# Gated attention: turned probabilities copied ahead of the next weight roundings on ScalarE, and the gate's output computed ahead of the next softmax's scaling on VectorE

### Which function is being tuned?

```python
def memory_attention(q_mem, mem, mem_norm_g, w_mem_kv):
    ...
    s = jnp.einsum('bshd,bmhd->bhsm', q, kv[:, :, 0]).astype(jnp.float32) * MEM_DH ** -0.5
    p = jax.nn.softmax(s, axis=-1).astype(q.dtype)
    return jnp.einsum('bhsm,bmhd->bshd', p, kv[:, :, 1]).reshape(B, S, MEMQ_W)

def even_layer(x, mem, norm_g, w_in, q_norm_g, w_uq, kv_norm_g, w_ukv, mem_norm_g, w_mem_kv, w_out):
    h = rms_norm(x, norm_g) @ w_in
    c_q, c_kv, k_pe, qkv_b, q_mem, gate = split_cols(h, EVEN_SPLITS)
    ...
    y = jnp.concatenate([o_a, o_b.astype(o_a.dtype), o_m.astype(o_a.dtype)], axis=-1) * jax.nn.silu(gate)
    return x + (y @ w_out).astype(x.dtype)
```

### Which lines change?

On ScalarE, the copies of the turned probabilities are issued ahead of all four first roundings of the next chunk; before, two of these roundings stood ahead of the copies and two behind them. On VectorE, where a couple completes a gate pair, the product of outputs and gate is issued ahead of the scaling of the next couple's probabilities; before, it stood behind it. No instruction is added or removed.

```diff
                     p, _, last = gate_chunk(couples, c)
-                    for start, end in ((0, 2), (2, 4)):
-                        if c + 1 < len(couples):
-                            chunk(c + 1, start, end)
-                        else:
-                            for q in range(start, end):
-                                rounded(ST[then], 0, q)
-                        if start == 0:
-                            turned_copy(heads, a + 2 * c)
+                    turned_copy(heads, a + 2 * c)
+                    if c + 1 < len(couples):
+                        chunk(c + 1, 0, 4)
+                    else:
+                        for q in range(4):
+                            rounded(ST[then], 0, q)
                     if last == st.upp:
                         act.wait_ge(pair_out, st.pair0 + p + 1)
                         af(gs[:, (st.pair0 + p) % 2, :, :], ps[:, banks(st, p), 0:T], ACT.Sigmoid).then_inc(g_sig, 1)
@@ -2244,11 +2242,11 @@
                     if c + 1 < len(couples):
                         softmax_in(couples[c + 1], a + 2 * c + 2)
                     keep(heads, a + 2 * c)
-                    if c + 1 < len(couples):
-                        softmax_out(couples[c + 1], a + 2 * c + 2)
                     if last == st.upp:
                         dve.wait_ge(at_done, a + 2 * c + 2)
                         gate_out(st, p, heads[-1]["gate"], x_at + 2 * p, x_count + p + 1)
+                    if c + 1 < len(couples):
+                        softmax_out(couples[c + 1], a + 2 * c + 2)
```

### Where does the old version spend its time?

One profiled execution on the slowest core, in us unless ns is written; L12 is line 12 of the kernel. 1 busy time (PEld: TensorE's weight loads), 2 busy tenths in 40 slices (PEclk: granted clock), 3 DMA queues, 4 the chain that ended last, 5 costly groups with the idle time before them and its releaser, 6 DMA issues.

```text
span 2250.1 us, 38617 instructions
## 1 busy us (share of the span) xinstructions
PE 2170.6 (96%) x12276; PEld 1873.6 (83%) x12276; DVE 1190.7 (53%) x1874; ACT 1256.7 (56%) x2255; POOL 1779.8 (79%) x1401
## 2 busy tenths in 40 slices
PE   8999998999999999989999999999999999999997
PEld 7887887888888888778888878888888888877886
DVE  6466775245661267742556644534634654388612
ACT  6475456565555456555666455446655544466654
POOL 7798687988989866689888757776799887655795
PEclk9999999999999999999999999999999999999998
DMA  7565435666667544456666535554476655533463
GB/s 261 188 182 165 127 103 160 187 184 186 187 195 212 177 136 130 126 157 189 184 200 200 154 119 160 173 182 140 145 210 190 199 181 182 173 116 119 140 192 128
DMA packets 211828, 379.06 MB, mean 168 GB/s; under 512 B 23648, under 2 KB 34528, under 8 KB 211552
## 3 DMA queue, kind: packets, MB, share of 16 engines
q1 hardware_dynamic: 207360, 369.52, 53.8%
q10 hardware_dynamic: 4320, 7.66, 1.0%
HBM read 374.99 MB, written 2.10 MB: 168 GB/s over the span
## 4 chain that ended last, share of the span: by engine, by line
PE 53%; POOL 26%; issue 14%; DVE 5%; ACT 1%; POOLq 1%; DVEq 0%; ACTq 0%
PE ps L517 31%; POOL w_lo L438 26%; PE ps L518 16%; PE ps L785 1%; PE ps L636 1%; DVE sm L2207 1%; PE ps L807 1%; PE ps L761 0%; POOLq L437 0%; PE ps L797 0%; ACT w_hi L894 0%; PE ps L547 0%; PE ps L591 0%; PE ps L504 0%; PE ps L506 0%
## 5 line engine op out<-in xcount | busy, mean ns | idle before, releaser
L438 POOL TENSOR_TENSOR w_lo<-raw,w_hi 128x512 fp32r<-128x512 f32 (+1 forms) x1386 | 1765.0, 1292 | 448.8 <-ACT w_hi L894 400.6
L894 ACT ACTIVATE w_hi<-raw 128x512 fp32r<-128x512 f32 (+1 forms) x1420 | 863.1, 618 | 755.1 <-PE ps L518 669.3
L517 PE MATMUL ps<-xa,w_hi 128*128 128x512 f32 x2832 | 1011.5, 401 | 15.9 <-DVE xa L1585 8.3
L518 PE MATMUL ps<-xa,w_lo 128*128 128x256 f32 x2832 | 793.8, 280 | 0.0
L517 PE MATMUL ps<-xb,w_hi 128*128 128x512 f32 x2160 | 762.0, 398 | 3.9 <-POOL w_lo L438 2.4
L517 PEld LDWEIGHTS ps<-xa,w_hi 128*128 128x128 f32 x2832 | 534.0, 189 | 146.8 <-issue 12.4
L518 PE MATMUL ps<-xb,w_lo 128*128 128x256 f32 x2160 | 602.4, 279 | 0.0
L518 PEld LDWEIGHTS ps<-xa,w_lo 128*128 128x128 f32 x2832 | 536.9, 190 | 0.9
L517 PEld LDWEIGHTS ps<-xb,w_hi 128*128 128x128 f32 x2160 | 405.3, 188 | 101.1 <-POOL w_lo L438 2.7
L518 PEld LDWEIGHTS ps<-xb,w_lo 128*128 128x128 f32 x2160 | 406.8, 188 | 0.6
L1536 DVE TENSOR_SCALAR tb<-ps 128x512 f32<-128x512 f32 x111 | 76.2, 686 | 314.9 <-PE ps L518 313.8
(11 more groups left out here) (334 smaller groups left out, 2131.0 us busy)
## 6 DMA issues: line engine op xcount, KB each, us to landing
raw<-w_gate_dram SPq DMA_DIRECT2D x128, 256.0 KB, 3.1
raw<-w_ogz_dram SPq DMA_DIRECT2D x128, 256.0 KB, 3.1
raw<-w_odin_dram SPq DMA_DIRECT2D x128, 256.0 KB, 3.0
raw<-w_evmoba_dram SPq DMA_DIRECT2D x112, 256.0 KB, 3.0
raw<-w_ein_dram SPq DMA_DIRECT2D x96, 256.0 KB, 3.2
raw<-w_evout_dram SPq DMA_DIRECT2D x80, 256.0 KB, 3.0
raw<-w_odgate_dram SPq DMA_DIRECT2D x72, 256.0 KB, 2.9
raw<-w_einz_dram SPq DMA_DIRECT2D x64, 256.0 KB, 3.0
```

What stands on the lines that cost most here:

```text
L438: nc.gpsimd.tensor_tensor(w_lo[:, slot, 0:n], raw[:, at, 0:n], w_hi[:, slot, 0:n].bitcast(F32), SUB).then_inc(lo_pool, 1)
L517: mm(ps[:, bank + b, :], w_hi[:, slot, at], x[:, x0 + k, :], start=(k == 0), stop=False)
L518: ins = mm(ps[:, bank + b, 0:T], w_lo[:, slot, at], x[:, x0 + k, 0:T], start=False, stop=(k == st.blocks - 1))
L894: af(w_hi[:, slot, 0:n], raw[:, at, 0:n], ACT.Copy).then_inc(act_rounded, 1)
```

### What were the times without the change?

| | |
|---|---|
| time, median of 3 runs | 2251.91 us (2245.56 to 2254.37) |
| the profiled execution's own time | 2251.91 us, span 2250.1 us |
| TensorE busy | 2170.6 us, 96% |
| GpSimd busy | 1779.8 us, 79% |
| ScalarE busy | 1256.7 us, 56% |
| VectorE busy | 1190.7 us, 53% |
| mean granted TensorE clock | 0.988 of full |

### Faster or slower?

Change in run time: +0.58%.

| | before | after |
|---|---|---|
| median | 2251.77 us (8 runs) | 2262.97 us (8 runs, 2258.2 to 2272.99) |
| ratio to before | | 1.0058, 95% interval 1.0043 to 1.0074 |
| span of the profiled execution | 2250.1 us | 2267.1 us |

The account below looks back on a forecast made before the run. The prediction took TensorE to set the pace where the change acts. Late low halves +3, late probabilities +8 and -6 us given back made +5 us on 2251.9, so 2257 us, range 2247 to 2269.

Parts of the forecast that it names:

- +8 us for late probabilities: VectorE, four short gate couples: gate instructions ahead of the next softmax's second half make probabilities some 2 us later, +8 us.
- the 6 us given back: VectorE: next scores no longer wait behind the gate, roundings leave the scaling's moment; 1.4 to 1.5 us a couple, -6 us.
- the old 9.2 us: Last gated attention stage before the change: TensorE's six waits for the scaled probabilities, 9.2 us, the longest 2.0.
- The crowding: GpSimd slowing VectorE's scaling (L2207); if it vanished, all 9.2 us back with no late unit would give 2243 us.
- the forecast sum of 5 us: Whole kernel: late low halves +3, late probabilities +8, given back -6, together +5 us on 2251.9.
- The prediction's opening step: Last gated attention stage: TensorE sets the pace, busy 169.79 of 180.00 us, VectorE 128.69, ScalarE 121.12.
- +3 us for late low halves: ScalarE roundings behind the copies: first low half late in up to 19 couples with masks, about four charged, +3 us.
- The forecast 0.8 us a chunk: Next chunk's first unit: low half ready near 2026.1, TensorE wants it at 2025.29, 0.8 us lost.

### Why the prediction's range held, and which of its steps failed

The forecast was 2257 us, within 0.5% of before as the likeliest case, in a range of 2247 to 2269 us. The time was 2262.97 us, 0.58% above before (interval 0.43 to 0.74%): inside the range and on the expected side, but 6 us above the likeliest value, and on the border of what was forecast as within 0.5%.

**The main cause.** On VectorE, the four instructions of the gate's product (2.9 us) stand ahead of the scaling of the next couple's probabilities, and in the eight couples with short chunks TensorE has only four units, 5.8 us of work, to cover that. At three places, where a gate couple is followed by such a chunk, it waits 2.5 to 2.6 us for the probabilities, and behind each of these waits its granted clock fell. With this part alone the kernel took 2261.21 us against 2250.43 us (ratio 1.0043), and the eight couples 84.8 us against 77.8 us. With the whole change except that the old order was kept in the four short gate couples, they took 74.6 us instead of 85.1. Of these 10.5 us, 3.7 are idle time of TensorE, and 6.8 are the same matrix work at a granted clock of 0.90 instead of 1.00. Why the clock falls isn't tested by itself; that it falls behind the long waits is what the profiles show.

**The term "+8 us for late probabilities" came out by luck, and the 6 us given back were too few.** The prediction counted four places where the probabilities come 2 us late. There are three: behind the fourth gate couple TensorE has eight units of work and doesn't wait. At the three it waits 8.2 us together, because each wait is longer than 2 us. On the other side the prediction gave back 6 us, because the next couple's scores no longer wait behind the gate and because the scaling no longer meets GpSimd. Measured, nearly all of the old 9.2 us went (0.4 us are left outside the three places). So these two terms, charged at +2 us, are -0.6 us of waits. The crowding did go: the 32 scaling instructions of the eight couples took 678 ns on average before and 317 ns after. It went with the ScalarE part, which has the same 317 ns alone, while the VectorE part alone left it at 648. It moved rather than vanished: VectorE's small instruction behind each pair of row maxima (128x2 elements, 16 of them) rose from 336 to 942 ns on average, which takes back 9.7 of the 11.6 us that VectorE had saved.

**The step that was left out is TensorE's clock.** The sum counted waits only. Behind the first long wait, of 2.58 us, the granted clock was 0.66, and eight score products took 1.66 us instead of 0.93, the outputs 1.55 instead of 0.88: 1.4 us in these two alone. In the eight couples idle time rose by 3.4 us and busy time, for the same work, by 3.9 us; the waits alone are 1.6 us less than the forecast sum of 5 us, both together 2.3 us more. Before, the clock fell in two places of these couples too, and TensorE was busy 2.9 us longer than at full clock, but that cost nothing: the same order run with a full clock took 77.6 us against 77.8 us. There VectorE was the slower side, busy for 71.4 of the 77.8 us. The prediction's opening step, that TensorE sets the pace where the change acts, was read from the average of the whole stage (169.79 against 128.69 us busy of 180) and doesn't hold in the eight couples. In the whole change with the old order at each stage's end, the clock fell behind two of the three long waits instead of all three, and the couples took 83.2 us against 85.1 us.

**The term "+3 us for late low halves" was right in its mechanism, but not as a cost of its own.** The forecast 0.8 us a chunk was measured as 0.84 to 1.04 us ahead of short chunks and 0.6 us ahead of the first long one, with 0.1 us ahead of the next two, and as 0.46 us where the stage hands over to the output product. The prediction charged four places; the last stage had six, with 5.0 us together. With the ScalarE part alone these waits sum to 7.2 us, more than twice what was charged, and the kernel wasn't slower at all (ratio 0.9999): the same roundings leave the moment of the scaling, so that the wait for the probabilities shrinks by 6.6 us, and nine waits of at most 1.0 us leave the clock at 1.00. One rounding put back ahead of the copies took them all away. Here the Trainium skill, "SBUF — State Buffer", section "Who interferes with whom", bears on the trace: VectorE in a two-port mode and GpSimd lock each other out of a shared port for a whole instruction. The trace agrees: the scaling took 0.285 us at best and up to 1.406 us while GpSimd ran, and after the change, when none of the 32 met a GpSimd instruction, none took more than 0.350 us. No run shows in which mode VectorE ran them.

**Not foreseen, and not explained: the output products behind the stages.** In the profile after, both ran at 0.3533 us a pair instead of 0.3467 us, some 4 us in all, with no idle time and a full granted clock. The order written for the engines isn't shown to be the cause. With two roundings again ahead of the copies in each stage's last couple, both ran at 0.3467 us; but so they did with the ScalarE part alone, where the first low half came late, and with one rounding ahead of the copies, where it didn't, both ran at 0.3533. The same two paces stand in stretches that are the same in all kernels: between 1000 and 1070 us the profile of before has 0.3467 us and the profile of after 0.3533. What sets the pace stays open, and with it up to 4 of the 13 us.

### What carries over to other kernels?

Where one engine feeds another that has little work to cover a delay, put what is waited for ahead of what is merely due: here 2.9 us moved in front of a 1 us step cost 7 us in eight couples, while in the ten couples of the two earlier stages, which have twice the cover, the whole change cost under 2 us. Ask which engine is the fuller one in the very stretch that changes, and not over the stage. Charge a long wait of the matrix engine with what follows it at the lower clock; where the matrix engine had slack, as before the change, the lower clock cost nothing. Don't add waits up over two changed engines: the ScalarE part alone took 3.3 us off the eight couples, and none of that was left beside the VectorE part. Two changes that go in together are to be measured apart, and a difference between two profiles is to be looked for in unchanged stretches as well.

### What did the runs show of the hardware that was not expected?

- TensorE has two paces at full granted clock and without idle time: a pair of a 512-column and a 256-column product took either 0.3467 or 0.3533 us, and held one of them through the main loop of an output stage (243 or 244 against 239 or 240 instructions in 42 us). Which one it is differs between executions in stretches where the programs are the same (244 against 240 instructions between 1010 and 1052 us).
- With the ScalarE part alone, nine waits of TensorE of up to 1.0 us for low halves (7.2 us together) left its granted clock at 1.00 over the stage, while waits of 2.5 to 3.2 us, fewer in number, went with 0.90 to 0.94. It isn't fixed by the wait: two waits of 2.0 us were each followed by a fall in the kernel before (0.96) and by none in a run with the same order in this stage (1.00), and one wait of 2.5 us left the clock at full.
- A VectorE instruction on 128x2 elements is delayed by GpSimd like a large one: with the ScalarE part alone, the one behind each pair of row maxima took 228 ns at best, 888 at the median and 1340 at most. Those of 228 ns had at most 0.02 us of a GpSimd subtraction beside them, and the long ones had subtractions beside them over practically their whole length. Before, its median was 228 ns.
